# RMS norms of the residual rows in two halves of the columns, in a hybrid decoder block on eight cores

### What does this kernel compute?

```python
def rms_norm(x, g):
    y = xf * lax.rsqrt(jnp.mean(xf * xf, axis=-1, keepdims=True) + EPS)
    return y * g
h = h + mix @ w_out                     # stage 0, then norm_x and the queries w_xq
h = h + attn_out @ w_xo                 # stage 1, then norm_ffn and the FFN
h = h + (silu(hn @ w_gate) * (hn @ w_up)) @ w_down   # stage 2
return rms_norm(h, norm_final_g)
```

### What was edited?

Tile 1 of each stage's row products goes one half of the columns after the other, each over all units: the first half is told by `half_full`, and `prod` is counted unit by unit in the second half. In stage 1 tile 0's transposes stand before units 0 and 1 of that second half (before: ahead of units 5 and 6). ScalarE squares each half of `h` by itself; VectorE makes `sb = sa / D + EPS` of the left sum, which is the bias of `ln`. VectorE scales by halves, and the four transposes of a half wait for that half alone. Stage 2 had its tile 1 in halves already.

```diff
-TURNS_AFTER = (5, 6)
 def transposes(n, half):
-    pe.wait_ge(S["xn_ready"], n + 1)
+    if n < N_X:
+        pe.wait_ge(S["xn_ready"], n + 1)
+    else:
+        pe.wait_ge(S["xn_half"], 2 * (n - N_X) + half + 1)
...
+def row_half(v, a_hi, a_lo, e, first, final):
+    s = v % RING
+    cs = slice(e * HALF, (e + 1) * HALF)
+    return three(PS[:, 2 + e, :], a_hi[:, chunk_cols(1)], a_lo[:, chunk_cols(1)],
+                 w_hi[s][:, cs], w_lo[s][:, cs], first, final)
+
+def second_tile(first_unit, operands, first, turn=False):
+    count = len(operands)
+    for e in range(2):
+        for i, (a_hi, a_lo) in enumerate(operands):
+            if turn and e and i < 2:
+                transposes(N_FFN, i)
+            last = row_half(first_unit + i, a_hi, a_lo, e, first and i == 0, i == count - 1)
+            if e:
+                last.then_inc(S["prod"], 1)
+        if e == 0:
+            last.then_inc(S["half_full"], 1)
...
-for u in range(KT):
-    if u in TURNS_AFTER:
-        transposes(N_FFN, TURNS_AFTER.index(u))
-    row_products(U_XO + u, ot_hi[:, u, :], ot_lo[:, u, :], 1, u == 0, u == KT - 1)\
-        .then_inc(S["prod"], 1)
+second_tile(U_XO, [(ot_hi[:, u, :], ot_lo[:, u, :]) for u in range(KT)], True, True)
...
+def row_stats(n):
...
+    act.wait_ge(S["h_added"], added)
+    act.activation(junk[:, 0:HALF], h[:, t, 0:HALF], ACT.Square, accum_out=stat["sa"][:, p])\
+        .then_inc(S["sa_ready"], 1)
+    act.wait_ge(S["h_added"], added + 1)
+    act.activation(junk[:, HALF:], h[:, t, HALF:], ACT.Square, accum_out=stat["ss"][:, p])\
+        .then_inc(S["ss_ready"], 1)
+    act.wait_ge(S["ss_ready"], n + 1)
+    act.wait_ge(S["sb_ready"], n - N_X + 1)
+    act.activation(stat["l"][:, p], stat["ss"][:, p], ACT.Ln, bias=stat["sb"][:, p], scale=1.0 / D)\
+        .then_inc(S["ln_ready"], 1)
...
 # ScalarE, stage 1: the order of the calls is kept
-norm_stats(N_FFN)
+row_stats(N_FFN)
 high(U_FF)
 norm_high(N_FFN, 0)
 high(U_FF + 1)
 norm_high(N_FFN, 1)
 high(U_FF + 2)
-norm_stats(N_FFN + 1)
+row_stats(N_FFN + 1)
...
 # VectorE, norm_rows
+for e in range(2):
+    cs = slice(e * HALF, (e + 1) * HALF)
+    dve.scalar_tensor_tensor(dst[:, cs], src[:, cs], col["r"], norm_gain(n)[:, cs],
+                             ALU.mult, ALU.mult).then_inc(S["xn_half"], 1)
...
 # VectorE, add_rows
-    dve.wait_ge(*(S["half_full"], 1) if stage == 2 else
-                (S["prod"], used((U_XK_ROWS, U_FF)[stage] - 1)))
+    dve.wait_ge(S["half_full"], stage + 1)
...
+dve.wait_ge(S["sa_ready"], OT * stage + t + 1)
+dve.tensor_scalar(stat["sb"][:, t:t + 1], stat["sa"][:, t:t + 1], 1.0 / D, EPS,
+                  ALU.mult, ALU.add).then_inc(S["sb_ready"], 1)
```

More of the change, by code:

```diff
@@ L279, in block_kernel @@
         gate_ab = sb("gate_ab", [P, CPB, 2 * NH])
-        stat = {k: sb("stat_" + k, [P, 2]) for k in ("ss", "t", "l", "y", "u", "v", "r")}
+        stat = {k: sb("stat_" + k, [P, 2]) for k in ("ss", "sa", "sb", "t", "l", "y", "u", "v", "r")}
         osm = {k: sb("osm_" + k, [P, OT, NH]) for k in
@@ L289, in block_kernel @@
         S = {}
-        for name in ("half_full fin_ready scaled_ready row_in ones_made row_full gain_made tables_in const_in const_made nega_ready wab_hi wab_ready x_in0 x_in1 h_in gain_in "
+        for name in ("half_full xn_half sa_ready sb_ready fin_ready scaled_ready row_in ones_made row_full gain_made tables_in const_in const_made nega_ready wab_hi wab_ready x_in0 x_in1 h_in gain_in "
                      "w_hi w_lo prod rows_full out_stored "
@@ L619, in _ @@
                     unit(v)
-                sp.wait_ge(S["xn_ready"], N_FFN)
+                sp.wait_ge(S["xn_half"], 2 * OT)
                 sp.dma_start(gains[0][:, :], g_fin.broadcast_to([P, D])).then_inc(S["gain_in"], 16)
@@ L992, in last_units @@
                     count = len(operands)
[L993 to L1002, removed]
+                    for i, (a_hi, a_lo) in enumerate(operands):
+                        if split_at:
+                            at, hi_ready, lo_ready = split_at
+                            wait_split(at + i, hi_ready, lo_ready)
+                        last = row_products(first_unit + i, a_hi, a_lo, 0, first and i == 0, i == count - 1)
+                    last.then_inc(S["rows_full"], 1)
+                    second_tile(first_unit, operands, first)
                 def column_unit(v, bank, turned_with=None):
@@ L1168, in _ @@
                         elif j == NF - 1:
[L1169 to L1184, removed]
+                            last_units(v - 1, [(ff_hi[i % HR][:, :], ff_lo[i % HR][:, :]) for i in (j - 1, j)], False,
+                                       (j - 1, "ffh_ready", "ffl_ready"))
                     else:
@@ L1212, in norm_stats @@
                     act.activation(stat["l"][:, p], stat["ss"][:, p], ACT.Ln, bias=EPS, scale=1.0 / D)\
+                        .then_inc(S["ln_ready"], 1)
+                    act.wait_ge(S["ln_ready"], n + 1)
+                    act.activation(stat["y"][:, p], stat["l"][:, p], ACT.Exp, scale=-0.5)\
+                        .then_inc(S["root_ready"], 1)
+                def row_stats(n):
+                    t = (n - N_X) % OT
+                    p = slice(t, t + 1)
+                    added = 4 * ((n - N_X) // OT) + 2 * t + 1
+                    if n < N_FFN:
+                        act.wait_ge(S["xn_ready"], n - 1)
+                    else:
+                        act.wait_ge(S["xn_half"], 2 * (n - 1 - N_X))
+                    act.wait_ge(S["h_added"], added)
[7 more added lines that the diff above has]
+                    act.activation(stat["l"][:, p], stat["ss"][:, p], ACT.Ln, bias=stat["sb"][:, p], scale=1.0 / D)\
                         .then_inc(S["ln_ready"], 1)
@@ L1557, in _ @@
                         high(U_OUT_HEADS + i + AHEAD)
-                    norm_stats(N_X + t)
+                    row_stats(N_X + t)
                 for half in range(2):
@@ L1619, in _ @@
                 for t in range(OT):
-                    norm_stats(N_FIN + t)
+                    row_stats(N_FIN + t)
                 act.wait_ge(S["scaled_ready"], 1)
@@ L1696, in norm_factor @@
                     dve.wait_ge(S["root_ready"], n + 1)
-                    dve.tensor_scalar(col["t"], col["ss"], 1.0 / D, EPS, ALU.mult, ALU.add)\
+                    rest = EPS if n < N_X else col["sb"]
+                    dve.tensor_scalar(col["t"], col["ss"], 1.0 / D, rest, ALU.mult, ALU.add)\
                         .then_inc(S["t_ready"], 1)
@@ L1715, in norm_rows @@
                         dve.wait_ge(S["gain_in"], 16 if n < N_X else 48 if n < N_FIN else 64)
-                    dve.scalar_tensor_tensor(dst, src, col["r"], norm_gain(n), ALU.mult, ALU.mult)\
-                        .then_inc(S["xn_ready"], 1)
+                    if n < N_X:
+                        dve.scalar_tensor_tensor(dst, src, col["r"], norm_gain(n), ALU.mult, ALU.mult)\
+                            .then_inc(S["xn_ready"], 1)
+                        return
+                    for e in range(2):
+                        cs = slice(e * HALF, (e + 1) * HALF)
+                        dve.scalar_tensor_tensor(dst[:, cs], src[:, cs], col["r"], norm_gain(n)[:, cs],
+                                                        ALU.mult, ALU.mult).then_inc(S["xn_half"], 1)
                 def norm_low(n, half):
@@ L1961, in add_rows @@
                         cs = slice(e * HALF, (e + 1) * HALF)
-                        if stage == 2 and t and e:
-                            dve.wait_ge(S["prod"], used(UNITS - 1))
+                        if t and e:
+                            dve.wait_ge(S["prod"], used((U_XK_ROWS, U_FF, UNITS)[stage] - 1))
                         dve.tensor_tensor(h[:, t, cs], h[:, t, cs], PS[:, 2 * t + e, :], ALU.add)\
                             .then_inc(S["h_added"], 1)
+                    dve.wait_ge(S["sa_ready"], OT * stage + t + 1)
+                    dve.tensor_scalar(stat["sb"][:, t:t + 1], stat["sa"][:, t:t + 1], 1.0 / D, EPS,
+                                      ALU.mult, ALU.add).then_inc(S["sb_ready"], 1)
                 dve.wait_ge(S["gain_made"], 1)
```

### Where does the old version spend its time?

One profiled execution on the slowest core, in us unless ns is written; L12 is line 12 of the kernel. 1 busy time (PEld: TensorE's weight loads), 2 busy tenths in 40 slices (PEclk: granted clock), 3 DMA queues, 4 the chain that ended last, 5 costly groups with the idle time before them and its releaser, 6 DMA issues.

```text
span 804.6 us, 17403 instructions; the slowest of 8 cores (790.2 to 805.3 us)
## 1 busy us (share of the span) xinstructions
PE 757.1 (94%) x6984; PEld 704.2 (88%) x6984; DVE 409.9 (51%) x1115; ACT 455.7 (57%) x981; POOL 328.0 (41%) x220
## 2 busy tenths in 40 slices
PE   6889989999999999898999999899979999999995
PEld 3889889999999998897898879889858999999994
DVE  4858786978788887969363522433332011010012
ACT  5657757677676767675573743454444344444443
POOL 1000000000000000436657665766346888888882
PEclk9999989999999999999999999999998999999999
DMA  7521232223223143565556454365163666656631
GB/s 211 151 85 55 59 77 48 64 61 61 64 38 87 22 91 76 137 186 111 153 140 176 134 169 117 105 186 150 58 190 124 184 183 187 183 186 188 187 119 53
DMA packets 70417, 97.63 MB, mean 121 GB/s; under 512 B 38017, under 2 KB 48577, under 8 KB 70338
## 3 DMA queue, kind: packets, MB, share of 16 engines
q1 hardware_dynamic: 70338, 96.53, 43.8%
HBM read 89.67 MB, written 6.85 MB: 120 GB/s over the span
## 4 chain that ended last, share of the span: by engine, by line
PE 72%; DVE 15%; ACT 5%; DMA 4%; issue 3%; SPq 1%; POOL 0%; DVEq 0%; ACTq 0%; POOLq 0%
PE PS L637 18%; PE PS L638 18%; PE PS L639 18%; DVE k_t L1786 3%; DVE tri_terms L1881 2%; PE PS L656 2%; DVE inv L1885 2%; DMA quad<-inv 2%; PE PS L817 2%; PE PS L790 2%; PE PS L740 1%; PE PS L725 1%; DVE x_in L1716 1%; PE PS L839 1%; PE PS L756 1%
## 5 line engine op out<-in xcount | busy, mean ns | idle before, releaser
L1642 POOL TENSOR_TENSOR w_lo<-w_raw,w_hi 128x1024 fp32r<-128x1024 f32 (+1 forms) x192 | 318.6, 1683 | 208.5 <-ACT w_hi L1201 208.5
L637 PE MATMUL PS<-xt_hi,w_hi 128*128 128x260 f32 (+1 forms) x704 | 212.2, 301 | 2.4 <-issue 1.5
L638 PE MATMUL PS<-xt_lo,w_hi 128*128 128x260 f32 (+1 forms) x704 | 202.0, 287 | 0.0
L639 PE MATMUL PS<-xt_hi,w_lo 128*128 128x260 f32 (+1 forms) x704 | 202.0, 287 | 0.0
L1201 ACT ACTIVATE w_hi<-w_raw 128x1024 fp32r<-128x1024 f32 x134 | 137.8, 1051 | 7.5 <-DMA w_raw<-in_w_units 7.3
L637 PEld LDWEIGHTS PS<-xt_hi,w_hi 128*128 128x128 f32 x704 | 136.4, 194 | 3.7 <-issue 2.9
L638 PEld LDWEIGHTS PS<-xt_lo,w_hi 128*128 128x128 f32 x704 | 136.3, 194 | 1.6 <-issue 1.6
L639 PEld LDWEIGHTS PS<-xt_hi,w_lo 128*128 128x128 f32 x704 | 136.1, 193 | 0.0
L637 PE MATMUL PS<-mt_hi,w_hi 128*128 128x256 f32 x416 | 118.8, 286 | 1.7 <-DVE mt_lo L1722 1.1
L638 PE MATMUL PS<-mt_lo,w_hi 128*128 128x256 f32 x416 | 118.4, 285 | 0.0
L639 PE MATMUL PS<-mt_hi,w_lo 128*128 128x256 f32 x416 | 118.3, 284 | 0.0
(11 more groups left out here) (254 smaller groups left out, 1435.7 us busy)
## 6 DMA issues: line engine op xcount, KB each, us to landing
w_raw<-in_w_units SPq DMA_DIRECT2D x134, 512.0 KB, 3.7
x_in<-in_x SPq DMA_DIRECT2D x16, 512.0 KB, 4.8
z_mat<-rows SPq DMA_DIRECT2D x8, 512.0 KB, 5.7
tri<-a_mat SPq DMA_DIRECT2D x16, 256.0 KB, 2.8
inv<-x_mat SPq DMA_DIRECT2D x2, 512.0 KB, 6.1
tri<-tri SPq DMA_DIRECT2D x32, 32.0 KB, 3.1
quad<-inv SPq DMA_DIRECT2D x32, 32.0 KB, 2.8
x_in<-in_mem SPq DMA_DIRECT2D x2, 512.0 KB, 6.6
```

Of the source, the lines that this page charges most:

```text
L637: nc.tensor.matmul(dst, a_hi, b_hi, start=first, stop=False)
L638: nc.tensor.matmul(dst, a_hi, b_lo, start=False, stop=False)
L639: return nc.tensor.matmul(dst, a_lo, b_hi, start=False, stop=last)
L1642: last = pool.tensor_tensor(w_lo[s][:, cs], w_raw[s][:, cs], w_hi[s][:, cs].bitcast(f32), ALU.subtract)
```

### How long did it take before?

| | us |
|---|---|
| median of 3 runs | 807.11 |
| lowest, highest run | 801.75, 841.27 |
| profiled execution, its own time | 807.33 |
| span on the page (slowest core 805.3) | 804.6 |
| TensorE busy | 757.1 (94%) |
| ScalarE busy | 455.7 (57%) |
| VectorE busy | 409.9 (51%) |
| GpSimd busy | 328.0 (41%) |

### What was expected?

The prediction took TensorE to bound the kernel, with the change acting where it stands still. Its terms, 1.7 (FFN gap) + 1.4 (stage 0) - 0.3 (tail), gave 2.8 us more; it expected 809.5 us, range 801 to 817.

### Did it help?

Run time went up by 0.83%.

| | before | after |
|---|---|---|
| median of 21 runs, us | 804.2 | 810.23 |
| ratio after / before | | 1.0083, 95% interval 1.0067 to 1.0098 |
| profiled execution: its own time, span on the page, us | 807.33, 804.6 | 810.59, 808.4 |
| TensorE busy, us | 757.1 | 757.1 |

A forecast was written before the change was run, and what follows sets the result against it.

The forecast's parts named there:

- Loads: Gap before the FFN: later buffer release delays the third load, tile 1's squares begin near 602.6 instead of 600.45; FFN 1.7 us later.
- Scaling: Gap before the FFN: the transposes start one half of the scaling earlier, saving about 0.6 us.
- Stage 0: In stage 0 a high part waits for a load released 2 us later and pushes the squares back; about 1.4 us net cost.
- Tail: At the kernel's tail: a gain of about 0.3 us.
- The rival on the fast side: Loads land in time, gap falls 2 us, clock stays up, giving back up to 3 us more; about 802 us; 3 in 10.
- The rival on the slow side: Loads issued in a burst land so late that the first FFN units wait too; 10 us in all, 820 us.

### Why was the prediction right in direction and low in size?

**The main cause.** The change computes tile 1 half by half, so the eight weight buffers are released in its second half only. The loads then come late and in a burst, and ScalarE, whose program has three high parts of weights ahead of tile 1's squares, stands still until they land. With this order of the products alone, and the norms whole as before, the kernel took 1.0077 of the time before; with the change whole, 1.0083. With the order put back and the halved norms kept, TensorE's gap before the FFN fell from 12.1 to 8.8 us (8.06 before the change). A second cause, VectorE's scaling behind GpSimd's low part, is worth 1.5 to 2.6 us of that gap.

**Loads, forecast: ScalarE's third high part waits for a load, the squares of tile 1 begin 2.15 us later, and the FFN starts 1.7 us later.** The mechanism was right. On three cores, the slowest among them, the squares began right behind the third high part; on the other five behind VectorE's add of tile 1, which follows low parts of tile 0 whose input ScalarE makes between the same high parts. Moving the high parts behind the squares, with the late releases kept, gave the same 8.8 us gap as the order put back. Up to the squares the size was nearly right too. At the median core the third high part began 2.7 us behind tile 1 (by the row's end), where the forecast has 2.9, and the squares 3.9 us behind it, where the forecast has 3.5 (before: 1.4). The forecast put the squares 0.6 us behind the start of the third high part, where the rows have 0.96, so its own load gives 3.9. On the slowest core it was 3.9 and 4.9 us. Its third load had been under way for 7.3 us, with the DMA engines busy 0.94 of that time; over the eight cores that load took 4.4 to 7.3 us, against 4.4 to 5.4 for the load of the same unit before.

**Scaling, forecast: the transposes start one half of the scaling earlier, about 0.6 us.** This step failed, and it is most of what the forecast lacks at this gap. The forecast made the way from the squares to the first FFN product 0.45 us shorter (1.7 less 2.15); it took 8.15 us at the median core (7.2 to 8.5) instead of 6.55, so 1.6 longer. With the squares 2.6 us later, that is about the 4.1 us by which the gap grew. The transposes did start behind the first half alone, on the slowest core at 609.02, where the second half ended at 609.63. But the two halves of the scaling took 3.5 to 4.1 us instead of the 1.4 of two undisturbed halves, because a low part of GpSimd stood in front of one of them; on the slowest core the first half alone took 2.9 us. There, and alike on three more cores, the change lets VectorE read the left sum as an operand, one small instruction grew from 0.15 to 0.21 us, and the scaling, which had begun 0.05 us ahead of GpSimd's low part, now began 0.01 us behind it. On the other four GpSimd, late with a burst of four low parts, came in between the two halves. With GpSimd's low part held until the rows were scaled, the FFN gap fell from 12.1 to 10.6 us with late releases, and from 8.8 to 6.2 us with early ones. The Trainium skill, page "SBUF — State Buffer", section "SBUF: two separate sides", says that VectorE and GpSimd share a pair of ports under an exclusive lock: between a VectorE instruction with two inputs in SBUF and a GpSimd instruction that reads SBUF, whichever starts first keeps the pair to its end and "the other fully blocks". The traces agree: 2.9 us is 0.75 plus most of GpSimd's 2.34, and before the change it was GpSimd that grew, from 2.4 to 3.44 us. That the 0.06 us alone flipped the order is read from the traces; it was not tried by itself. Even undisturbed the gain is smaller than forecast: with GpSimd held off, the way from the squares to the first FFN product took 6.35 us on five cores, 0.2 less than before, since the second squares, the longer `ln` and the small instruction add 0.3 us.

**Stage 0, forecast +1.4 us: a high part waits for its load.** Measured +1.3 at the median core, up to +2.5. The wait is real: with the order of the products alone and whole norms this gap was 10.6 us instead of 9.3. But a second wait, not forecast, runs beside it. The scaling of tile 0 lost the port too (3.6 us instead of 1.28), and VectorE adds tile 1 only behind it. Either wait is enough: the gap was 10.4 us with the order put back and 10.4 with GpSimd held off, and 8.8 with both. That the size fits is in part luck. On the slowest core, where this gap was longest, the granted clock read 0.53 in the 3.4 us behind it, and the stage behind it took 64.5 us instead of 63.1.

**Tail, forecast -0.3 us.** Measured -0.5.

**The rival on the fast side**, loads in time and the clock kept, did not happen. Even with the gap down to 6.2 us, 3.9 us of it one idle stretch, the granted clock fell and read 0.62 in the 7.5 us behind it. The rival on the slow side, FFN units that wait for weights, did not happen either: the FFN took 189.3 us, against 189.5.

**The time.** That 810.23 us came so close to the forecast of 809.5 is luck: two errors nearly cancel. The kernel before measured 804.2 us over 21 runs, where the forecast stood on 807.11 from three, and the change cost 6.7 us where 2.8 were forecast. (807.11 and 2.8 make 809.9; the forecast doesn't say where the other 0.4 went.) The halved norm itself shortens the gaps: with the releases as before and GpSimd held off, the FFN gap was 1.9 us and the tail 0.4 us shorter than in the kernel before. That this makes the kernel faster is not shown: it took 0.9983 of the time before (0.9955 to 1.0012).

### What carries over to other kernels?

When an engine's work is reordered so that a consumer gets its input sooner, look at what else its counts release: here the buffers of eight loads, and behind them every engine that meets those loads in program order. Put work that waits for a transfer behind the steps of a chain that others wait for. And where VectorE and GpSimd begin within 0.1 us of each other, look at both timelines before an operation on the chain is lengthened or split: here VectorE lost nothing when it began 0.05 us ahead, and 2.1 us when it began 0.01 us behind.

### What did the runs show of the hardware?

A `tensor_scalar` on 128x1 took 0.15 us with a constant and 0.21 us with a second operand read per row; ScalarE's `ln` on 128x1 took 0.20 us with the constant bias and 0.30 with the bias read from SBUF. Of the eight weight loads (512 KB each) that tile 1 of stage 1 releases, the first took a median over the cores of 3.9 us from issue to landing before and 4.1 after, the third 4.9 and 6.0, the eighth 5.4 and 9.5: before they were issued over 10.5 us, after over 5.3. Windows of the kernel after, core 2, in the burst, show the DMA engines full. TensorE stood idle from 598.3 to 609.0; its granted clock still averages 0.94 from 599 to 602 and reads 0.50 from there on:

```profile
596.00:599.00 3.00, 2.28 (x11) 1.54 (x9) 0.00 (x0) 1.19 (x2) 0.06 (x1) 1.00 1.01 356
599.00:602.00 3.00, 0.00 (x0) 0.00 (x0) 1.62 (x3) 1.89 (x3) 3.00 (x2) 0.94 0.98 322
602.00:605.00 3.00, 0.00 (x0) 0.00 (x0) 1.10 (x3) 2.72 (x8) 3.00 (x2) 0.50 1.02 416
605.00:611.60 6.60, 1.97 (x8) 1.57 (x8) 5.09 (x7) 2.17 (x5) 3.25 (x2) 0.50 0.29 119
```
